# Differential attention: the order of VectorE's work within a step (low part of the turned chunk, score maxima)

### Which function is being tuned?

```python
sc = jnp.einsum('bqhd,bkhd->bhqk', qb, k) * scale
mask = k_chunk[:, None, None, :] <= (pb // CHUNK)[:, None, :, None]
sc = jnp.where(mask, sc, jnp.finfo(jnp.float32).min)
pr = jax.nn.softmax(sc, axis=-1).reshape(b, ATT_HEADS, 2, Q_BLOCK, s)
a = pr[:, :, 0] - lam * pr[:, :, 1]
return jnp.einsum('bhqk,bkhe->bqhe', a.astype(v.dtype), v)
```

### Which lines change?

In each step VectorE's program names the low part of the turned chunk ahead of the two score maxima; the instructions, their operands and their waits are the same.

```diff
                     for j, (turned_part, scored_part, value_part, part) in enumerate(steps):
+                        if turned_part:
+                            at_split(R - 1, *turned_part)
                         if scored_part:
                             for h in range(2):
                                 mask_max(R + 1, *scored_part, h)
-                        if turned_part:
-                            at_split(R - 1, *turned_part)
                         if 0 <= R < TILES and j == min(1, len(steps) - 1):
                             combine(R)
```

### What does the profiler show before the change?

One profiled execution on the slowest core, in us unless ns is written; L12 is line 12 of the kernel. 1 busy time (PEld: TensorE's weight loads), 2 busy tenths in 40 slices (PEclk: granted clock), 3 DMA queues, 4 the chain that ended last, 5 costly groups with the idle time before them and its releaser, 6 DMA issues.

```text
span 1738.1 us, 22885 instructions
## 1 busy us (share of the span) xinstructions
PE 1701.3 (98%) x8296; PEld 1418.6 (82%) x8296; DVE 1087.6 (63%) x2151; ACT 665.6 (38%) x1184; POOL 272.3 (16%) x194
## 2 busy tenths in 40 slices
PE   7999999999999999999999998999999899999998
PEld 6888888888788888888888887888888788888887
DVE  5538566645877877747777776777867453424242
ACT  5423233224333323215455454554555442323231
POOL 0000000265522332311110022111111040000000
PEclk9999999999999999999999999999999999999999
DMA  7447999754425433297677558856567865353532
GB/s 242 139 162 298 384 350 335 251 155 144 146 76 167 120 99 114 80 293 242 197 202 233 137 165 247 248 172 179 167 176 224 290 232 189 109 182 112 180 111 71
DMA packets 161886, 331.04 MB, mean 190 GB/s; under 512 B 15714, under 2 KB 60770, under 8 KB 156258
## 3 DMA queue, kind: packets, MB, share of 16 engines
q1 hardware_dynamic: 160610, 327.38, 59.4%
q10 hardware_dynamic: 1152, 2.10, 0.3%
HBM read 218.26 MB, written 111.16 MB: 190 GB/s over the span
## 4 chain that ended last, share of the span: by engine, by line
PE 87%; DVE 5%; DMA 3%; issue 2%; POOL 1%; ACT 1%; SPq 1%; DVEq 0%; ACTq 0%
PE bank L1245 14%; PE bank L1246 14%; PE bank L1247 14%; PE bank L1422 13%; PE bank L1327 5%; PE bank L1329 5%; PE bank L1330 5%; PE bank L1382 5%; PE bank L1354 3%; PE bank L1355 3%; PE bank L1365 3%; DVE e L2181 2%; DVE at_lo L2217 1%; PE bank L1255 1%; PE bank L1402 1%
## 5 line engine op out<-in xcount | busy, mean ns | idle before, releaser
L1327 PE MATMUL bank<-ht,a_op 128*128 128x512 f32 x504 | 196.3, 390 | 2.4 <-DVE stage L1958 1.2
L1330 PE MATMUL bank<-ht,a_op 128*128 128x512 f32 x504 | 196.1, 389 | 0.0
L1329 PE MATMUL bank<-ht,a_op 128*128 128x512 f32 x504 | 196.1, 389 | 0.0
L1720 ACT ACTIVATE e<-e,nbias 128x128 f32<-128x128 f32 (+15 forms) x128 | 153.6, 1200 | 80.7 <-DVE nbias L2190 80.6
L2181 DVE CUSTOM_DVE_ANT_0 e<-bank,zeros 128x512 f32<-128x512 f32 x192 | 124.9, 688 | 90.3 <-PE bank L1355 90.1
L1245 PE MATMUL bank<-ht,w 128*128 128x512 f32 x448 | 174.4, 389 | 0.0
L1246 PE MATMUL bank<-ht,w 128*128 128x512 f32 x448 | 174.3, 389 | 0.0
L1247 PE MATMUL bank<-ht,w 128*128 128x512 f32 x448 | 174.3, 389 | 0.0
L1422 PE MATMUL bank<-ht,w 128*128 128x512 f32 x624 | 168.7, 395 | 0.0
L1229 POOL TENSOR_SCALAR mask<-kc,qc 128x128 f32<-128x128 f32 (+3 forms) x64 | 87.7, 1370 | 495.8 <-DVE mx L2181 495.3
L1382 PE MATMUL bank<-at_hi,v_sl 128*128 128x256 f32 (+1 forms) x576 | 118.9, 285 | 14.7 <-DVE at_lo L2217 14.2
(11 more groups left out here) (188 smaller groups left out, 3515.7 us busy)
## 6 DMA issues: line engine op xcount, KB each, us to landing
w<-split_s SPq DMA_DIRECT2D x92, 512.0 KB, 4.8
raw<-in_w_in SPq DMA_DIRECT2D x64, 512.0 KB, 5.4
split_s<-piece SPq DMA_DIRECT2D x24, 1024.0 KB, 5.7
q_st<-qk_s SPq DMA_DIRECT2D x128, 128.0 KB, 4.9
ring<-gate_s SPq DMA_DIRECT2D x64, 256.0 KB, 3.4
ht_s<-ht SPq DMA_DIRECT2D x6, 2048.0 KB, 9.5
gate_s<-gate_st SPq DMA_DIRECT2D x48, 256.0 KB, 4.9
qk_s<-stage SPq DMA_DIRECT2D x48, 192.0 KB, 3.9
```

Of the source, the lines that this page charges most:

```text
L1327: nc.tensor.matmul(out[:], hi, right[:, k, 0, :], start=k == 0 and not adds, stop=False, skip_group_check=adds)
L1329: nc.tensor.matmul(out[:], hi, right[:, k, 1, :], start=False, stop=False, skip_group_check=adds)
L1330: mm = nc.tensor.matmul(out[:], lo, right[:, k, 0, :], start=False, stop=k == 3, skip_group_check=adds)
L1720: nc.scalar.activation(e, e, ACT.Exp, bias=nbias[G % 2][:, h:h + 1], scale=SCALE, accum_out=esum[G % 2][:, h:h + 1]).then_inc(exp_done, 1)
```

### How long did it take before?

| | before |
|---|---|
| time, median of 3 runs (range) | 1740.54 us (1738.75 to 1743.53) |
| the profiled execution: time / span | 1740.0 us / 1738.1 us |
| TensorE matmul busy, whole span | 1701.3 us |
| VectorE busy, whole span | 1087.6 us |
| 778 to 1380 us: TensorE, VectorE, ScalarE busy | 584.11, 445.07, 305.01 us |
| score maximum of 128x512 (L2181), mean | 688 ns |
| low part (L2217), 160 instances, mean | 607 ns |
| high part (L1729), 160 instances, mean | 528 ns |
| granted TensorE clock, share of full speed | 0.999 |

### Faster or slower?

The kernel now needs 0.96% more time.

The changed kernel takes 1756.9 us (median of 4 runs, 1755.74 to 1761.53) against 1740.65 us (1738.75 to 1743.53) for the kernel before: slower, ratio 1.0096, 95% interval 1.0081 to 1.0112, or 16.3 us. In the profiled executions the span grew from 1738.1 to 1753.9 us, by 15.8 us.

A forecast was written before the change was run, and what follows sets the result against it. The prediction took TensorE to bound the attention stage, the only place where the change acts. From 1740.5 us, 12 us won back and 2 us of cost gave about 1731 us, between 1722 and 1744.

The forecast's parts named there:

- What bounds the stage: Attention stage, 778 to 1380 us: TensorE bounds it, busy 584 of 602 us, VectorE 445.
- The gain: Value products' wait for the low part in the attention stage: half to two thirds of 20 us back, 10 to 13 us.
- true loss of 20 us: Value products' wait for the low part by the weight loads: 28.0 - 38 x 0.2, about 20 us.
- The cost: VectorE waits for the high part while scores lie ready, 0.3 to 1 us a step; mostly slack, 2 us for short rounds.
- The sum: Whole kernel: 1740.5 - 12 + 2, about 1731 us.
- The way to slower that was named: Short rounds: a closed loop costs some 34 of 68 rounds 0.5 us; with 8 us won back, 1749 us; slower 0.13.
- The ring: Short rounds: loop of high part, low part, maxima, exponential, next high part closes; some 34 of 68 rounds lose 0.5 us.

### Why was the prediction wrong?

The forecast was 1731 us, faster, with a range up to 1744 us; the kernel takes 1756.9 us, 16.3 us more than before.

**The main cause.** The attention runs in rounds, one for each tile of 128 queries, and a round in one to five steps of up to 512 keys. For each chunk of probabilities that TensorE has turned (transposed) ScalarE copies the high part out of its PSUM bank, and VectorE then takes the low part, which needs that copy. Placed in front of the score maxima, the low part makes the maxima wait for ScalarE too; in the first step of a round the high part stands behind an exponential of up to 2 us. A score product can start only when the maximum of the score three before it has freed its PSUM bank, so TensorE stops there: 33.6 us in 33 places by its weight loads, where the kernel before had 0.3 us. In the rounds of three to five steps the kernel before ended the first maximum 0.87 us after its scores, and TensorE wanted the bank back 2.25 us after them on average; the changed kernel ended it 2.41 us after them. With the low part in front only in the first step of each round, the kernel took 1756.48 us, the whole loss; in front only in the later steps it took 1750.05 us, so these cost something too. With it between the two maxima, so that the first maximum frees its bank without waiting for ScalarE, it took 1739.02 us, no loss. With all exponentials cut to 128 keys, the new order cost 3.9 us (1743.61 against 1739.71 us) instead of 16.3.

**What bounds the stage: right.** TensorE was said to be the bound and VectorE not. Over all kernels tried the time rose with TensorE's idle time, from 35.2 us idle at 1739.02 us to 61.9 us idle at 1771.44 us.

**The gain: came, but its base was too large.** 10 to 13 us were to come back from the value products' wait for the low part. By the matmuls that wait went from 14.2 to 3.4 us, 10.8 us won. The forecast took a true loss of 20 us, from the loads' wait less an estimated 0.2 us a place. That can't be: TensorE was idle for 17.9 us in the whole stage, and 28.0 us by the loads against 14.2 us by the matmuls is 0.36 us a place.

**The cost: this step failed.** The forecast saw that VectorE would wait for the high part while scores lie ready, put that at 0.3 to 1 us a step, set it against 131.4 us of idle time ahead of the maxima, and took 2 us. The wait was 1.9 us in the first step of a round (120.4 us in 64 rounds), and 144.9 us in all. And the idle time lay *before* the scores were ready, so it couldn't absorb a delay after them. What counts is how long after its scores a maximum may end before TensorE wants the bank back. In one such place (a round with exponentials of 1792 keys) the first scores were ready at 958.1 us and VectorE was free at 958.6; TensorE wanted the bank back near 959.6. With 0.6 us for the maximum, 0.4 us were left for a wait. The high part came at 960.2 and TensorE stood still for 1.9 us. The forecast had no term for the bank at all. The new wait is 21.5 us by the matmuls in place of the 2 us.

**The sum.** By the matmuls, -10.8 + 21.5 us gives +10.7 us; TensorE's idle time in the attention stage grew by 10.4 us. Its busy time grew by 3.9 us, and another 1.7 us of idle time came in the first 778 us, which the change doesn't touch. Together these are 16.0 us; the span grew by 15.8 us.

**The way to slower that was named: half right.** It had the high part, the maxima and the exponential in a ring in some 34 *short* rounds, 1749 us. The link from the exponential to the high part is real, but no score product waits in the rounds of one or two steps (22 of the 64 that turn a tile): all 33 waits are in rounds of three to five steps, where exponentials are long, and the link back to TensorE is the score bank. The ring itself hardly turned: in the rounds of three to five steps the first high part ended 1.07 us after the first scores, against 0.92 us before.

What stays open: a fourth score bank would test the bank by itself. It wasn't tried, as scores, gates, turned chunks and values hold all eight. The last 3.9 us, which stay with short exponentials, are put down to the turning, the high part's copy and ScalarE's square and output split ahead of it from the trace alone.

### What carries over to other kernels?

An instruction moved forward in an in-order queue brings its own waits with it: everything behind it now waits for its producer too, so look at when that producer is ready in each step, and not at its mean. Idle time of the engine before an instruction isn't slack after it; ask instead when the next user of the buffer that it frees will want it. Where two consumers share an engine, put first the one whose input is ready first, and free the buffer that is wanted back first before waiting for anyone else. Here that kept the old time (1739.02 us with the low part between the maxima) and won nothing over it.

The Trainium skill, page "Perfetto Trace Analysis", section "Matmuls", says that independent matmul groups should rotate through different PSUM banks so that their evacuation overlaps the next group. This case agrees, as long as the evacuation, here the score maximum, ends before the bank is wanted again: with three banks there were 0.3 us of waits with the maxima first and 33.6 us with the low part first.

### What did the runs show of the hardware?

The stalls seem to cost some clock as well. TensorE's busy time grew by 3.9 us between the two profiled executions, with the same 8296 matmuls. Windows of 4 us of the changed kernel (busy us of PE, PEld, DVE, ACT and POOL, then granted clock, DMA share, GB/s):

```profile
1260.00:1264.00 4.00, 4.00 (x25) 3.32 (x23) 3.17 (x10) 1.76 (x2) 2.00 (x1) 1.00 1.03 378
1264.00:1268.00 4.00, 2.09 (x13) 1.57 (x11) 2.75 (x7) 3.47 (x7) 0.00 (x0) 0.95 0.19 64
1268.00:1272.00 4.00, 4.00 (x18) 3.48 (x17) 3.93 (x9) 0.60 (x1) 0.00 (x0) 0.62 0.19 61
1272.00:1276.00 4.00, 4.00 (x34) 3.88 (x33) 3.13 (x12) 0.49 (x1) 0.45 (x1) 1.00 0.29 88
```

TensorE was busy for only 2.09 of 4 us, and then the mean granted clock fell to 0.62, a mix of its two levels (1.2 and 2.4 GHz), before it came back. The same stands at 1080 to 1088 us and at 1292 to 1300 us, so three times in the attention stage; the kernel before shows it there once:

```profile
1372.00:1376.00 4.00, 1.88 (x9) 1.55 (x8) 0.00 (x0) 0.87 (x2) 0.00 (x0) 0.87 0.87 329
1376.00:1380.00 4.00, 4.00 (x14) 3.13 (x14) 1.34 (x3) 1.22 (x3) 0.00 (x0) 0.71 0.16 49
```

Adding up the missing clock over these windows gives 5.2 us after and 1.7 us before, and the 3.5 us between them are nearly the whole growth of the busy time. Over more runs the difference is smaller: the changed kernel's four runs had 0.996 or 0.997 of the full clock, while 14 runs of the kernel before spread from 0.996 to 1.000 with a mean of 0.998, so an estimate from these is about 2 us. The Trainium skill, page "TensorE: Matmul & The Clock Gate", section "What's actually happening", says that the throttled clock is the default and activity releases it; the trace agrees, with a clock lowered right after a stretch half idle.

Another surprise was how little ScalarE's load matters by itself: short exponentials took its busy time from 665.6 to 569.4 us, and in the old order the kernel's time stayed the same (1739.71 and 1740.1 us).
